# Output product and first feed-forward blocks of the last layer in halves of the tokens

**Profile.** The page is one execution under the profiler, slowest core; times in us unless marked ns, Lnnn a source line. Parts: engine busy times, 40 slices in busy tenths (PEclk is TensorE's granted clock), DMA queues, the critical chain, the costliest instruction groups (busy, mean ns, idle before and its releaser), DMA issues.

```text
span 2076.0 us, 24785 instructions
## 1 busy us (share of the span) xinstructions
PE 2001.6 (96%) x9671; PEld 1605.0 (77%) x9671; DVE 1067.6 (51%) x1419; ACT 714.1 (34%) x1022; POOL 36.2 (2%) x64
## 2 busy tenths in 40 slices
PE   7999899999999999899999998999999969999998
PEld 5988778888887777678888887766778848888887
DVE  4544554534565445555434466665645575533554
ACT  4353332212243444432212242444433332222232
POOL 1000000000000000000000001000000000000000
PEclk9999999999999999999999999999999989999999
DMA  4321233233233221233333235112323313333322
GB/s 127 102 62 62 62 101 92 85 108 100 78 104 131 73 82 61 62 99 86 94 107 101 78 102 119 61 55 66 79 61 102 101 41 102 91 91 101 88 77 79
DMA packets 297976, 180.18 MB, mean 87 GB/s; under 512 B 22295, under 2 KB 294784, under 8 KB 297896
## 3 DMA queue, kind: packets, MB, share of 16 engines
q1 hardware_dynamic: 297880, 179.08, 30.2%
q10 hardware_dynamic: 16, 0.02, 0.0%
HBM read 176.85 MB, written 2.20 MB: 86 GB/s over the span
## 4 chain that ended last, share of the span: by engine, by line
PE 89%; DVE 5%; ACT 3%; issue 2%; SPq 0%; DMA 0%; ACTq 0%; DVEq 0%
PE psum L1395 27%; PE psum L1396 26%; PE psum L1397 26%; PE psum L1624 2%; DVE wl L907 1%; PE psum L1577 1%; PE psum L1655 1%; PE psum L1586 1%; PE psum L1548 1%; PE psum L1599 1%; ACT wh L567 1%; PE psum L1632 1%; PE psum L1637 1%; DVE ss L916 1%; PE psum L1515 1%
## 5 line engine op out<-in xcount | busy, mean ns | idle before, releaser
L907 DVE TENSOR_TENSOR wl<-stage,wh 128x2048 fp32r<-128x2048 f32 (+3 forms) x182 | 367.6, 2020 | 131.3 <-ACT wh L567 130.6
L567 ACT CAST wh<-stage 128x2048 fp32r<-128x2048 f32 (+3 forms) x182 | 307.0, 1688 | 226.3 <-PE psum L1397 219.9
L1395 PE MATMUL psum<-x2l,wh 128*128 128x512 f32 x768 | 304.2, 396 | 10.4 <-DVE wl L907 10.4
L1395 PE MATMUL psum<-xl,wh 128*128 128x512 f32 x736 | 301.2, 409 | 9.8 <-DVE xl L922 9.1
L1396 PE MATMUL psum<-x2h,wl 128*128 128x512 f32 x768 | 300.3, 391 | 0.0
L1397 PE MATMUL psum<-x2h,wh 128*128 128x512 f32 x768 | 300.3, 391 | 0.0
L1397 PE MATMUL psum<-xh,wh 128*128 128x512 f32 x736 | 288.9, 393 | 0.0
L1396 PE MATMUL psum<-xh,wl 128*128 128x512 f32 x736 | 288.5, 392 | 0.0
L1395 PE MATMUL psum<-hidl,wh 128*128 128x512 f32 x528 | 205.8, 390 | 2.6 <-DVE wl L907 2.6
L1396 PE MATMUL psum<-hidh,wl 128*128 128x512 f32 x528 | 205.4, 389 | 0.0
L1397 PE MATMUL psum<-hidh,wh 128*128 128x512 f32 x528 | 205.4, 389 | 0.0
(11 more groups left out here) (266 smaller groups left out, 2577.6 us busy)
## 6 DMA issues: line engine op xcount, KB each, us to landing
stage<-in_ffn_w_gate_dram SPq DMA_DIRECT2D x44, 512.0 KB, 3.9
stage<-in_ffn_w_up_dram SPq DMA_DIRECT2D x44, 512.0 KB, 5.2
stage<-in_w_in_dram SPq DMA_DIRECT2D x40, 512.0 KB, 4.2
stage<-in_a_w_in_dram SPq DMA_DIRECT2D x24, 512.0 KB, 4.7
stage<-in_ffn_w_down_dram SPq DMA_DIRECT2D x32, 384.0 KB, 4.1
stage<-in_w_gate_dram SPq DMA_DIRECT2D x22, 512.0 KB, 4.0
stage<-in_w_up_dram SPq DMA_DIRECT2D x22, 512.0 KB, 5.2
stage<-in_ffn_w_down_dram SPq DMA_DIRECT2D x32, 320.0 KB, 3.7
```

Of the source, the lines that this page charges most:

```text
L567: nc.scalar.copy(wh[:, par, 0:n], stage[:, par, 0:n]).then_inc(w_hi, 1)
L907: vec.tensor_tensor(wl[:, par, 0:n], stage[:, par, 0:n], wh[:, par, 0:n].bitcast(F32), ALU.subtract).then_inc(w_lo, 1)
L1395: mm(out, a_hi, b_lo, start=start, stop=False)
```

**Old kernel.**

| what | value |
|---|---|
| median of 3 runs | 2079.18 us (2077.94 to 2079.55) |
| the profiled execution | 2077.72 us, its span 2076.0 us |
| TensorE (PE) busy | 2001.6 us, 96% of the span |
| VectorE (DVE) busy | 1067.6 us, 51% |
| ScalarE (ACT) busy | 714.1 us, 34% |
| mean granted TensorE clock | 0.986 |
| chain that ended last, by engine | PE 89%, DVE 5%, ACT 3%, issue 2% |

**Reference program.**

```python
def rmsnorm_2(x, w):
    xf = x.astype(jnp.float32)
    y = xf * lax.rsqrt(jnp.mean(xf * xf, axis=-1, keepdims=True) + EPS)
    return (y * w.astype(jnp.float32)).astype(x.dtype)
...
        merged = g_a * (y_a @ w_branch_a[l]) + g_b * (y_b @ w_branch_b[l])
        x = x + rmsnorm_2(merged @ w_out[l], post_mix_w[l])
        h = rmsnorm_2(x, pre_ffn_w[l])
        f = (jax.nn.silu(h @ w_gate[l]) * (h @ w_up[l])) @ w_down[l]
        x = x + rmsnorm_2(f, post_ffn_w[l])
```

**Patch.** The output product `C_out` is done first for tokens 0 to 255 with all four weight blocks, then for tokens 256 to 511. Blocks 2 and 3 of its weights get buffers of their own (`wxh`, `wxl`), so that all four stay for the second half. The first two blocks of `up20` are done for the first half of the tokens, then for the second. Norm, residual, split and the squares for the next norm are done half by half. The gain of the first norm is applied when ScalarE copies the output from PSUM. In the cut diff the first `mixer_out` is ScalarE's, the second VectorE's, the third TensorE's:

```diff
+        wxh = at("wxh", 16, [P, 2, SLOT], F32R)
+        wxl = at("wxl", 32, [P, 2, SLOT], F32R)
+        rsm = at("rsm", 72, [P, S])
+        ssx = at("ssx", 74, [P, S])
...
+        HALF = [slice(0, S // 2), slice(S // 2, S)]
+        cout, up20 = st["C_out"].b0, st["up20"].b0
...
-            def linear(name, norm=None):
+            def linear(name, norm=None, begun=False):
                 s = st[name]
...
-                if last:
+                if begun:
+                    finish(0, 1)
+                elif last:
                     step(0, 0)
                     step(0, 1)
                 run_pairs(nc.scalar, s, step, 1)
...
             def feed_forward(f):
                 def norm():
-                    root((1, 3, 6)[f])
+                    root((1, 3)[f])
                     nc.scalar.preload_act_table(ACT.Sigmoid)
-                linear(f"up{f}0", norm)
+                if f == 2:
+                    mixer_out()
+                linear(f"up{f}0", norm, f == 2)
                 linear(f"down{f}0")
                 if f == 2:
...
                 linear(f"up{f}1")
                 nc.scalar.preload_act_table(ACT.Sqrt)
                 linear(f"down{f}1")
+            def mixer_out():
+                merges = merges_before(st["C_out"], 0)
+                def halves(h):
+                    if h < 4:
+                        act.wait_ge(cs_done, h + 1)
+                    else:
+                        act.wait_ge(mm_done, cout + h - 3)
+                    for a in range(2):
+                        t, q = 2 * (h % 4) + a, 2 * h + a
+                        half = HALF[h // 4]
+                        src = psum[:, 2 * (h % 2) + a, 0:S // 2]
+                        last = nc.scalar.activation(mixed[:, t, half], src, ACT.Identity,
+                                                    scale=gains[:, POSTMIX + t:POSTMIX + t + 1])
+                        if h == 7 and a == 1:
+                            last.then_inc(block_out, 4)
+                        if q >= 4:
+                            act.wait_ge(cs_add, q - 3)
+                        nc.scalar.activation(work[:, q % 4, 0:S // 2], src, ACT.Square).then_inc(cs_sq, 1)
+                def mixer_root(h):
+                    act.wait_ge(pm_sum, h + 1)
+                    nc.scalar.activation(rsm[:, HALF[h]], psum[:, 4 + h, HALF[h]], ACT.Sqrt, bias=eps[:, 0:1]
+                                         ).then_inc(pm_root, 1)
+                def ffn_root(h):
+                    act.wait_ge(xp_sum, h + 1)
+                    nc.scalar.activation(rs[:, HALF[h]], psum[:, 6 + h, HALF[h]], ACT.Sqrt, bias=eps[:, 0:1]
+                                         ).then_inc(xp_root, 1)
+                def tiles(h, t0, t1):
+                    for t in range(t0, t1):
+                        y = 8 * h + t
+                        act.wait_ge(xp_res, y + 1)
+                        nc.scalar.activation(xh[:, t, HALF[h]], res[:, t, HALF[h]], ACT.Identity,
+                                             scale=gains[:, PREFFN + t:PREFFN + t + 1]).then_inc(xp_hi, 1)
+                        if y >= 4:
+                            act.wait_ge(xp_add, y - 3)
+                        nc.scalar.activation(work[:, t % 4, S // 2:S], res[:, t, HALF[h]], ACT.Square).then_inc(xp_sq, 1)
+                def split_late(b):
+                    act.wait_ge(w_loaded[b % 2], ((cout + b) // 2 + 1) * 32 + merges * 16)
+                    act.wait_ge(mm_done, cout)
+                    nc.scalar.copy(wxh[:, b % 2, 0:SLOT], stage[:, b % 2, 0:SLOT]).then_inc(w_hi, 1)
+                def split_ahead(b):
+                    act.wait_ge(w_loaded[b % 2], ((up20 + b) // 2 + 1) * 32 + merges * 16)
+                    act.wait_ge(mm_done, cout + b + 1)
+                    nc.scalar.copy(wh[:, b % 2, 0:SLOT], stage[:, b % 2, 0:SLOT]).then_inc(w_hi, 1)
+                split(cout // 2, cout + 1, 1, SLOT, merges)
+                split_late(2)
+                halves(0)
+                split_late(3)
+                for h in range(1, 4):
+                    halves(h)
+                mixer_root(0)
+                halves(4)
+                tiles(0, 0, 2)
+                split_ahead(0)
+                halves(5)
+                tiles(0, 2, 5)
+                split_ahead(1)
+                halves(6)
+                tiles(0, 5, 8)
+                halves(7)
+                mixer_root(1)
+                ffn_root(0)
+                tiles(1, 0, 8)
+                ffn_root(1)
+                nc.scalar.preload_act_table(ACT.Sigmoid)
+                split(up20 // 2 + 1, up20 + 2, 0, SLOT, merges)
+                epilogue("up20", up20, 0, 0)
             def rows_of_rs(n):
                 act.wait_ge(rst_t, n + 1)
...
             attention_c()
             nc.scalar.preload_act_table(ACT.Sqrt)
-            linear("C_out")
-            root(5)
-            for t in range(DT):
-                act.wait_ge(sq_src, t + 1)
-                part_hi("post_mix", t, res[:, t:t + 1, :])
-            for t in range(DT):
-                act.wait_ge(ss_added, 8 * EVENT["post_mix"] + t - 3)
-                nc.scalar.activation(work[:, t % 4, :], res[:, t, :], ACT.Square).then_inc(tile_sq, 1)
             feed_forward(2)
-            act.wait_ge(norm_sum, 8)
+            act.wait_ge(norm_sum, 6)
             nc.scalar.activation(rst[:, :, :], psum[:, 4, 0:TT * 8].rearrange("p (t h) -> p t h", t=TT), ACT.Sqrt,
                                  bias=eps[:, 0:1]).then_inc(norm_root, 1)
...
                 vec.tensor_tensor(mgl[:, bass.ds(j, 1), :], total.unsqueeze(1),
                                   mgh[:, bass.ds(j, 1), :].bitcast(F32), ALU.subtract).then_inc(m_lo, 1)
-            def linear(name, norm=None):
+            def mixer_out():
+                def split_late(b):
+                    dve.wait_ge(w_hi, cout + b + 1)
+                    vec.tensor_tensor(wxl[:, b % 2, 0:SLOT], stage[:, b % 2, 0:SLOT], wxh[:, b % 2, 0:SLOT].bitcast(F32),
+                                      ALU.subtract).then_inc(w_lo, 1)
+                def halves(h):
+                    part = ss[:, HALF[h // 4]]
+                    for q in (2 * h, 2 * h + 1):
+                        dve.wait_ge(cs_sq, q + 1)
+                        if q:
+                            dve.wait_ge(cs_add, q)
+                        else:
+                            dve.wait_ge(ss_zero, 6)
+                        vec.tensor_tensor(part, part, work[:, q % 4, 0:S // 2], ALU.add).then_inc(cs_add, 1)
+                def mixer_rs(h):
+                    dve.wait_ge(pm_root, h + 1)
+                    vec.reciprocal(rsm[:, HALF[h]], rsm[:, HALF[h]]).then_inc(pm_rs, 1)
+                    dve.wait_ge(pm_rs, h + 1)
+                def ffn_rs(h):
+                    dve.wait_ge(xp_root, h + 1)
+                    vec.reciprocal(rs[:, HALF[h]], rs[:, HALF[h]]).then_inc(xp_rs, 1)
+                def scale(h, t):
+                    m = mixed[:, t, HALF[h]]
+                    vec.tensor_tensor(m, m, rsm[:, HALF[h]], ALU.mult).then_inc(xp_scaled, 1)
+                def add(h, t):
+                    r = res[:, t, HALF[h]]
+                    dve.wait_ge(xp_scaled, 8 * h + t + 1)
+                    vec.tensor_tensor(r, r, mixed[:, t, HALF[h]], ALU.add).then_inc(xp_res, 1)
+                def low(h, t):
+                    dve.wait_ge(xp_hi, 8 * h + t + 1)
+                    vec.scalar_tensor_tensor(out=xl[:, t, HALF[h]], in0=res[:, t, HALF[h]],
+                                             scalar=gains[:, PREFFN + t:PREFFN + t + 1],
+                                             in1=xh[:, t, HALF[h]].bitcast(F32), op0=ALU.mult, op1=ALU.subtract
+                                             ).then_inc(xp_lo, 1)
+                def add_square_of(h, t):
+                    y, part = 8 * h + t, ssx[:, HALF[h]]
+                    dve.wait_ge(xp_sq, y + 1)
+                    if y:
+                        dve.wait_ge(xp_add, y)
+                    else:
+                        dve.wait_ge(xp_zero, 1)
+                    vec.tensor_tensor(part, part, work[:, t % 4, S // 2:S], ALU.add).then_inc(xp_add, 1)
+                def tiles(h, t0, t1):
+                    for t in range(t0, t1):
+                        if t < DT:
+                            scale(h, t)
+                        if 1 <= t <= DT:
+                            add(h, t - 1)
+                        if t >= 2:
+                            low(h, t - 2)
+                            add_square_of(h, t - 2)
+                split(cout + 1, 1, SLOT)
+                split_late(2)
+                halves(0)
+                split_late(3)
+                vec.memset(ssx[:, :], 0.0).then_inc(xp_zero, 1)
+                for h in range(1, 4):
+                    halves(h)
+                dve.wait_ge(fin_res, DT)
+                mixer_rs(0)
+                tiles(0, 0, 2)
+                halves(4)
+                tiles(0, 2, 4)
```

(126 more changed lines are left out.)

**Forecast.** TensorE was taken to bound the kernel except for one hole. Gains of 25 and about 1.4 us, less 2.7, 3.5, 7 and 2.5, gave about 10.7 us, hence 2068.5 us, range 2062.5 to 2074.5.

**Effect.** Run time stayed within half a per cent, down by 0.29%.

The changed kernel took 2070.22 us (median of 7 runs, 2068.38 to 2071.21); the kernel before, with more runs beside it, 2074.19 us (median of 7, 2073.07 to 2079.55). The ratio, taken over all runs, is 0.9971, with a 95% interval of 0.9959 to 0.9982: faster by 0.29%, about 6.0 us (3.7 to 8.5). The two medians alone differ by 4.0 us, because the runs of the kernel before lie in two groups, three at 2077.94 to 2079.55 us and four at 2073.07 to 2074.19 us. Later, in further rounds, the changed kernel took 2070.22 us again, against 2078.97 us: ratio 0.9960 (0.9946 to 0.9974). What moves between the two sets is the kernel before, whose executions range from 2073.07 to 2080.23 us.

A forecast was written before the change was run, and what follows sets the result against it.

The forecast's parts named there:

- The way and the mechanism: Faster, chance 0.86, because the first half's norm and residual are hidden behind the second half's products on TensorE.
- the old hole with its half clock: Between output product and feed-forward's second block: about 25 us lost to two norms and residual, about 1.4 at half clock.
- two products of 256 columns for one of 512, 288 times: On TensorE, 288 products become 576, two taking 0.236 us against 0.227 us for one: 2.7 us added.
- losses in the output product: At the start, the second weight block's split is needed after 5.7 us, not 10.9: about 3.5 us lost.
- the second half's tiles and the small sums: At the end, eight tiles of four operations of about 0.4 us, with the small sums: 6 to 7 us lost.
- wait ahead of the third block: In the feed-forward, the third block's split and its free banks come 2 to 3 us late.
- The way to a slower kernel that the forecast named: VectorE and ScalarE fall behind in the output product, TensorE idles at half clock: about 2083 us; chance of slower 0.04.
- The end: Second half's norm beside 11.3 us of first-half products; ScalarE waits for the first half's feed-forward sum: 6 to 7 us lost.

The follow-up runs named there:

- the second trace: The changed kernel run again unchanged, beside the kernel before in the same rounds: 2070.22 us, ratio 0.9960.

**Why the prediction was right, and where its sum was off.**

The forecast was 2068.5 us, 10.7 us below 2079.18 us; measured were 2070.22 us and a gain of 6.0 us (3.7 to 8.5). The way and the mechanism were right, and the time fell in the range; the gain was forecast at nearly twice its size. That the time came within 1.7 us all the same is partly luck: the changed stretch gave 5.3 us, and in the first pair of traces 4.1 us more lay in parts of the kernel that the change does not touch.

The main cause of the measured outcome: TensorE no longer stands still while two norms and a residual are taken over all tokens, because the norm and residual of one half run beside products of the other. From the first output product to the end of the third feed-forward block the kernel took 102.95 us before and 97.64 and 96.97 us after, 5.3 and 6.0 us less. With the products of the feed-forward held until the second half's tiles were ready, and everything else as changed, the kernel took 2086.48 us, 16.3 us more, and was slower than before. The first half's norm beside the output product's second half was not undone by itself; the view of waits shows no wait of TensorE there. Filling the hole of the old kernel with idle products, so that TensorE kept its full clock, shortened this stretch by 0.9 us only: it is the length of the hole that counts.

The terms in the first trace of the changed kernel, all in this stretch:

| term | forecast, us | measured, us |
|---|---|---|
| the old hole with its half clock | -26.4 | -26.8 |
| two products of 256 columns for one of 512, 288 times | +2.7 | +3.8 |
| losses in the output product | +3.5 | +6.7 |
| the second half's tiles and the small sums | +7 | +6.7 |
| wait ahead of the third block | +2.5 | +2.3 |
| third block above 10.9 us (1.6 us of it half clock) | 0 | +1.9 |
| sum | -10.7 | -5.4 |

- The old hole was sized right: 26.4 us were put at it, and seven blocks at 10.88 us leave 26.8 us of the 102.95 us.
- The price of narrow products was too low. The forecast took 0.118 us between starts from ten starts of another stage; these begin with a step of 0.11 us, and the same stage goes on at 0.120 us, as the changed kernel does. With such products in sixteen blocks of the kernel before, a block rose from 10.88 to 11.52 us, 0.0133 us for each product of 512 columns. The Trainium skill's page "TensorE: Matmul & The Clock Gate", section "Wait — 56ns, not 53.3ns?", gives the number of columns over 2.4 GHz and about 2.5 ns more, which makes 109 ns for 256 columns as an estimate by that page; these traces show 120 ns, and the measurement decides.
- The term that was furthest off was the first hole, the wait for the second weight block's split in the output product, put at about 3.5 us: 6.7 us were lost there. The wait itself was sized nearly right, 3.84 us; a table load of 1.28 us on ScalarE, which the forecast does not name, lies in the chain ahead of it. What the forecast left out is what came with it: 0.62 us for the last merged tile, 1.1 us because 12 products behind the wait started 0.214 us apart and not 0.12 us, and about 1.1 us in small gaps around the waits and the norm's sum. In the second trace it was 22 products and 2.1 us. With the wait taken away (the second group of products on the first block's weights) the kernel took 2065.38 us, 4.8 us less, of which 3.5 us are seen in the stretch.
- The same omission again: the forecast charged the half clock to the old hole, and nothing to the waits it foresaw in the new order. After the 2.28 us wait ahead of the third block the products of one execution started 0.43 us apart for 3.4 us (granted clock 0.77 from 1710 to 1715 us), and from the block's first product to the first use of its result it took 12.8 us. In the other execution they did not (granted clock 1.00), and it took 11.2 us. Only 0.7 us of these 1.6 us show between the two stretches, as the second execution had more half clock behind the first wait. The Trainium skill, same page, section "What's actually happening", says of a kernel's start that the count of slow products varies from run to run of one kernel; these two traces show the same behind waits inside the kernel, with 12 and 22 slow products behind the first and eight and none behind the last.
- The way to a slower kernel that the forecast named, VectorE and ScalarE falling behind in the output product, came true only in small: apart from the waits of 3.84 and 0.62 us the view of waits shows none of TensorE there.
- The end was right in cause and size. ScalarE took the root of the first half's feed-forward norm before the second half's tiles, and waited for its sum; VectorE idled 3.30 us and spent 1.75 us on the reciprocal. With these two steps moved behind the tiles the kernel took 2064.86 us, 5.4 us less, and the part of the stretch in which they stand was 4.5 us shorter than in either trace of the changed kernel. So 4.5 us of this 6.7 us were the order of two instructions, not the work of the second half.
- What stays open: the measured 6.0 and 8.3 us of the two sets differ with the kernel before, which ran from 2073.07 to 2080.23 us. The part after the stretch was 347.7 us in the traces of before and of the old kernel with filled hole, and 345.4 to 345.9 us in five traces of kernels in the new order. The difference lies from the last sums on: 13.0 us to the end in the first two, 10.8 to 11.2 us in the five. But the kernel before with its products cut in two, the old order of work, also took 11.2 us there, at the full clock. So the old order does not always draw this half clock; what decides it, no run showed.

**What to carry to other kernels.**

Cutting a product in halves to hide a norm behind the other half pays only what is left after the narrower products, the earlier deadline of the next weights, and the new short waits; work these out one by one, and allow for a half-clock stretch behind each new wait of some microseconds, which may come or not. Then look at the in-order queues of the helper engines: a root or a reciprocal that nobody needs yet, placed ahead of the tiles that everybody waits for, cost 4.5 us here, where the change won 5.3 to 6.0 us in the same stretch. And read a price from rows far behind the last pause, not from the first ten.

**What the runs showed of the hardware.**

- The same program met the half clock after the same 2.28 us wait in one execution and not in another: third block 12.8 us against 11.2 us to the first use of its result, granted clock 0.77 and 1.00. Behind the same wait of 3.84 us, 12 products were at half clock in one execution (1.1 us lost) and 22 in the other (2.1 us).
- Idle products in a hole of 35 us held the granted clock at 1.00, where it was 0.67 over the hole's first 21 us without them; the stretch became 0.9 us shorter.
- Products of 256 columns start 0.120 us apart in the output product, in the feed-forward and in an earlier stage, at full granted clock; two of them cost 6% more than one of 512 columns (0.227 us).
- A reciprocal took 3.35 us for 512 columns and 1.75 us for 256, four to five times an addition of the same size (0.69 and 0.42 us).
